# Loading x in two blocks by quarters, filling four tiles together, and adding the forgetting mask on VectorE

## The edit

x comes in two blocks of 512 tokens, the first in four parts of two blocks of k each, the second in two parts. The first weights come in four parts of two blocks of k, issued by ScalarE instead of SyncE. Splits into high and low parts follow the parts. TensorE fills the first four value tiles together, part by part, each in its own bank, in place of one tile after the other. The warm-up ahead of them is 28 matmuls long instead of 42. The mask of the forgetting scores is no longer a matmul: VectorE adds it in PSUM in the operation that also takes the row maximum.

```diff
-WARM = 42
+WARM = 28
+XB = 512
+NXB = SEQ // XB
+X_PARTS = (4, 2)
+W_PARTS = 4
+def part_rows(parts, part):
+    return slice(KD // parts * part, KD // parts * (part + 1))
...
-            def load_x(i):
-                sp.dma_start(x_raw[:, :, xcols(i)], io["x_all"][i]).then_inc(x_loaded[i], 16)
+            def load_x(i, part):
+                rows = part_rows(X_PARTS[i], part)
+                sp.dma_start(x_raw[:, rows, xcols(i)], io["x_all"][i][:, rows, :]).then_inc(x_loaded[i][part], 16)
...
-            load_x(0)
-            for half in range(2):
-                rows = slice(KH * half, KH * half + KH)
-                wide = chunk_cols(0)
-                sp.dma_start(w_raw["R0"][:, rows, 0:wide], w_cat[:, wide * KH * half:wide * KH * (half + 1)].rearrange(
-                    "p (k e) -> p k e", k=KH)).then_inc(w_half[half], 16)
-            load_x(1)
-            load_x(2)
+            for i in range(NXB):
+                for part in range(X_PARTS[i]):
+                    load_x(i, part)
             sp.dma_start(pos[:], io["pos"]).then_inc(pos_loaded, 16)
-            load_x(3)
...
+            def first_tiles():
+                hi, lo, wide = w_hi["R0"], w_lo["R0"], chunk_cols(0)
+                for part in range(W_PARTS):
+                    rows = part_rows(W_PARTS, part)
+                    for t in range(XB // P):
+                        for k in range(rows.start, rows.stop):
+                            if t == 0:
+                                pe.wait_ge(hlo_done, k + 1)
+                                pe.wait_ge(wlo_first, part + 1)
+                            for m, (h, w) in enumerate(((hT_hi, hi), (hT_hi, lo), (hT_lo, hi))):
+                                mm = pe.matmul(bank[:, fill_bank(t), 0:wide], h[:, k, t * P:t * P + P], w[:, k, 0:wide],
+                                               start=(k == 0 and m == 0), stop=(k == KD - 1 and m == 2))
+                        if part == W_PARTS - 1:
+                            mm.then_inc(fill_ready, 1)
...
-                            pe.matmul(out, identb[:], mask[:, 512 * half:512 * half + 512], start=True, stop=False,
-                                      skip_group_check=True)
-                            pe.matmul(out, pick_p[:, 2 * p + hh, :], c_hl[:, 512 * half:512 * half + 512], start=False,
+                            pe.matmul(out, pick_p[:, 2 * p + hh, :], c_hl[:, 512 * half:512 * half + 512], start=True,
                                       stop=False, skip_group_check=True)
...
+            wide = chunk_cols(0)
+            for part in range(W_PARTS):
+                rows = part_rows(W_PARTS, part)
+                act.dma_start(w_raw["R0"][:, rows, 0:wide], io["w_cat"][:, wide * rows.start:wide * rows.stop].rearrange(
+                    "p (k e) -> p k e", k=KD // W_PARTS)).then_inc(w_part[part], 16)
             act.wait_ge(consts, 3)
             act.activation(sq_s[:, 0, :], neghalf[:], ACT.Copy)
-            x_split(0)
-            for half in range(2):
-                rows = slice(KH * half, KH * half + KH)
-                act.wait_ge(w_half[half], 16)
+            for part in range(W_PARTS):
+                x_split(0, part)
+                rows = part_rows(W_PARTS, part)
+                act.wait_ge(w_part[part], 16)
                 act.activation(w_hi["R0"][:, rows, :], w_raw["R0"][:, rows, :], ACT.Copy).then_inc(whi_first, 1)
...
-                    dve.tensor_reduce(rowmax[:, h:h + 1], flat(bank[:, SC + 2 * hh:SC + 2 * hh + 2, :]), AX.X, ALU.max
-                                      ).then_inc(max_done, 1)
+                    s = flat(bank[:, SC + 2 * hh:SC + 2 * hh + 2, :])
+                    dve.tensor_tensor_reduce(out=s, in0=s, in1=mask[:, 0:SEQ], scale=1.0, scalar=LOWEST, op0=ALU.add, op1=ALU.max,
+                                             accum_out=rowmax[:, h:h + 1]).then_inc(max_done, 1)
```

More of the change, by code:

```diff
@@ L27 @@
 MASKED = -(2.0 ** 100)
+LOWEST = -(2.0 ** 120)
 D, SEQ, DS, PAST, H, HD = 1024, 1024, 16, 2048, 8, 64
@@ L378, in build @@
         xm_loaded, small_loaded, pos_loaded = sem("xm_loaded"), sem("small_loaded"), sem("pos_loaded")
-        x_loaded = [sem(f"x_loaded{i}") for i in range(NX)]
+        x_loaded = [[sem(f"x_loaded{i}_{part}") for part in range(X_PARTS[i])] for i in range(NXB)]
         w_loaded = {name: sem(f"w_loaded{name}") for name in w_raw}
@@ L383, in build @@
         xn_loaded, mine_moved, warm = [sem(f"xn_loaded{i}") for i in range(XSLOTS)], sem("mine_moved"), sem("warm")
-        w_half = [sem(f"w_half{i}") for i in range(2)]
+        w_part = [sem(f"w_part{i}") for i in range(W_PARTS)]
         g_loaded, r_moved, summed, low_added = sem("g_loaded"), sem("r_moved"), sem("summed"), sem("low_added")
@@ L464, in xcols @@
         def xcols(i):
-            return slice(XP * i, XP * i + XP)
+            return slice(XB * i, XB * i + XB)
         def is_sb(p):
@@ L670, in fill @@
                     t = FILLS[n][2]
+                    if n < XB // P:
+                        if n == 0:
+                            first_tiles()
+                        return
                     for k in range(KD):
[L672 to L675, removed]
+                        if FILLS[n][1] == 0 and t == XB // P:
+                            pe.wait_ge(hlo_done, KD + k + 1)
                         for m, (h, w) in enumerate(((hT_hi, hi), (hT_hi, lo), (hT_lo, hi))):
@@ L921, in x_squares, with x_split @@
                     act.activation(x, x, ACT.Square, scale=D ** -0.5, accum_out=x_ms[:, t:t + 1]).then_inc(sq_done, 1)
-            def x_split(i):
-                if i == 0:
+            def x_split(i, part):
+                if i == 0 and part == 0:
                     act.wait_ge(g_loaded, 16)
-                act.wait_ge(x_loaded[i], 16)
-                for k in range(KD):
+                act.wait_ge(x_loaded[i][part], 16)
+                rows = part_rows(X_PARTS[i], part)
+                for k in range(rows.start, rows.stop):
                     act.activation(hT_hi[:, k, xcols(i)], x_raw[:, k, xcols(i)], ACT.Copy, scale=g_col[:, k:k + 1]).then_inc(hhi_done, 1)
@@ L1110, in s_sum @@
                                ).then_inc(ysq_done, 1)
+            wide = chunk_cols(0)
[3 more added lines that the diff above has]
+                    "p (k e) -> p k e", k=KD // W_PARTS)).then_inc(w_part[part], 16)
             act.wait_ge(consts, 3)
             act.activation(sq_s[:, 0, :], neghalf[:], ACT.Copy)
-            x_split(0)
-            for half in range(2):
-                rows = slice(KH * half, KH * half + KH)
-                act.wait_ge(w_half[half], 16)
+            for part in range(W_PARTS):
+                x_split(0, part)
+                rows = part_rows(W_PARTS, part)
+                act.wait_ge(w_part[part], 16)
                 act.activation(w_hi["R0"][:, rows, :], w_raw["R0"][:, rows, :], ACT.Copy).then_inc(whi_first, 1)
-            for i in range(1, NX):
-                x_split(i)
+            for part in range(X_PARTS[1]):
+                x_split(1, part)
             split(K_CHUNK[0])
@@ L1480, in s_end @@
                                          op1=ALU.mult).then_inc(y_done, 1)
[L1483 to L1486, removed]
+            for part in range(W_PARTS):
+                x_split(0, part)
+                rows = part_rows(W_PARTS, part)
+                dve.wait_ge(whi_first, part + 1)
                 dve.tensor_tensor(w_lo["R0"][:, rows, :], w_raw["R0"][:, rows, :], w_hi["R0"][:, rows, :].bitcast(F32), ALU.subtract
                                   ).then_inc(wlo_first, 1)
-            for i in range(1, NX):
-                x_split(i)
+            for part in range(X_PARTS[1]):
+                x_split(1, part)
             split(K_CHUNK[0])
@@ L1641, in core_inputs @@
         "x_mine": tiled(mine.T),
-        "x_all": np.stack([tiled(x[XP * i:XP * i + XP].T) for i in range(NX)]),
+        "x_all": np.stack([tiled(x[XB * i:XB * i + XB].T) for i in range(NXB)]),
         "x_nat": x.reshape(NT, P, D),
```

## The computation

```python
u = jnp.einsum("btd,de->bte", rmsnorm(x, norm_g), w_in)     # 1024 -> 4104
# forgetting attention, with c the cumulated log of the forget gate
s = jnp.einsum("bqhd,bkhd->bhqk", q, k) * (HEAD_DIM ** -0.5)
bias = cq[..., None] - ck[..., None, :]
mask = k_pos[None, :] <= q_pos[:, None]
p = jax.nn.softmax(jnp.where(mask, s + bias, -jnp.inf), axis=-1)
o = jnp.einsum("bhqk,bkhd->bqhd", p, v)
```

## Baseline

| | before |
|---|---|
| time, median of 3 runs (lowest to highest) | 346.58 us (346.37 to 346.72) |
| the profiled execution's own time | 346.18 us |
| its span, slowest core | 344.4 us |
| spans of the 8 cores | 341.6 to 344.4 us |
| TensorE matmul busy | 333.7 us (97%) |
| VectorE busy | 157.7 us (46%) |
| ScalarE busy | 119.1 us (35%) |
| bytes moved by DMA | 50.73 MB, 147 GB/s in the mean |
| granted TensorE clock, by core | 0.994 to 0.999 |

### Its profile

One profiled execution on the slowest core, in us unless ns is written; L12 is line 12 of the kernel. 1 busy time (PEld: TensorE's weight loads), 2 busy tenths in 40 slices (PEclk: granted clock), 3 DMA queues, 4 the chain that ended last, 5 costly groups with the idle time before them and its releaser, 6 DMA issues.

```text
span 344.4 us, 6520 instructions; the slowest of 8 cores (341.6 to 344.4 us)
## 1 busy us (share of the span) xinstructions
PE 333.7 (97%) x2792; PEld 299.1 (87%) x2792; DVE 157.7 (46%) x291; ACT 119.1 (35%) x220; POOL 28.8 (8%) x53
## 2 busy tenths in 40 slices
PE   8999999999989999999999999999999999999993
PEld 8899898998887997998896889989969978999762
DVE  0684845548730523314413338419417463764144
ACT  1685883243311610220200354423205251611121
POOL 8100444000000000000000000120000000300000
PEclk9999999999999999999999999999999999999998
DMA  5979862494210025305003588750007957990002
GB/s 153 291 238 295 293 227 78 167 273 156 78 46 2 2 75 171 122 10 236 3 0 124 176 313 266 256 152 2 0 2 209 309 216 230 295 352 6 2 0 69
DMA packets 17390, 50.73 MB, mean 147 GB/s; under 512 B 3705, under 2 KB 11001, under 8 KB 13258
## 3 DMA queue, kind: packets, MB, share of 16 engines
q1 hardware_dynamic: 17218, 50.06, 44.6%
q10 hardware_dynamic: 144, 0.26, 0.2%
HBM read 48.54 MB, written 1.77 MB: 146 GB/s over the span
## 4 chain that ended last, share of the span: by engine, by line
PE 79%; DMA 6%; SPq 5%; issue 3%; ACT 2%; DVE 2%; POOL 1%; POOLq 0%; DVEq 0%; ACTq 0%
PE bank L686 24%; PE bank L677 20%; PE bank L661 10%; DMA x_nat<-in_x_nat 6%; PE bank L729 4%; PE bank L751 3%; PE bank L776 3%; PE bank L829 2%; PE bank L800 2%; PE bank L868 2%; SPq L520 2%; PE bank L667 2%; SPq L558 2%; PE bank L722 1%; PE bank L891 1%
## 5 line engine op out<-in xcount | busy, mean ns | idle before, releaser
L677 PE MATMUL bank<-w_hiR,hT_hi 128*128 128x256 f32 (+1 forms) x256 | 74.5, 291 | 1.7 <-DVE v_new L1223 0.9
L677 PE MATMUL bank<-w_hiR,hT_lo 128*128 128x256 f32 (+1 forms) x256 | 72.1, 281 | 0.0
L677 PE MATMUL bank<-w_loR,hT_hi 128*128 128x256 f32 (+1 forms) x256 | 72.0, 281 | 0.0
L677 PEld LDWEIGHTS bank<-w_hiR,hT_hi 128*128 128x128 f32 x256 | 48.3, 189 | 4.5 <-issue 3.2
L686 PE MATMUL bank<-hT_hi,w_hiR 128*128 128x346 f32 (+1 forms) x144 | 48.3, 335 | 0.2 <-ACT v_nat L976 0.2
L677 PEld LDWEIGHTS bank<-w_loR,hT_hi 128*128 128x128 f32 x256 | 48.2, 188 | 0.0
L677 PEld LDWEIGHTS bank<-w_hiR,hT_lo 128*128 128x128 f32 x256 | 48.2, 188 | 0.0
L686 PE MATMUL bank<-hT_hi,w_loR 128*128 128x346 f32 (+1 forms) x144 | 46.4, 322 | 0.0
L686 PE MATMUL bank<-hT_lo,w_hiR 128*128 128x346 f32 (+1 forms) x144 | 46.2, 321 | 0.0
L1240 DVE TENSOR_TENSOR kT<-bank,scale_all 128x346 f32<-128x346 f32 (+1 forms) x24 | 12.2, 513 | 47.9 <-PE bank L686 46.3
L976 ACT ACTIVATE v_nat<-bank,x_rs 128x256 f32<-128x256 f32 x32 | 15.3, 477 | 49.5 <-PE bank L677 49.5
(11 more groups left out here) (222 smaller groups left out, 541.1 us busy)
## 6 DMA issues: line engine op xcount, KB each, us to landing
w_C<-in_w_cat SPq DMA_DIRECT2D x8, 1024.0 KB, 8.8
k_buf<-in_cache_k SPq DMA_DIRECT2D x8, 1024.0 KB, 7.2
v_buf<-in_cache_v SPq DMA_DIRECT2D x8, 1024.0 KB, 11.5
w_rawR<-in_w_cat SPq DMA_DIRECT2D x6, 1024.0 KB, 7.0
x_raw<-in_x_all SPq DMA_DIRECT2D x4, 1024.0 KB, 12.3
x_nat<-in_x_nat SPq DMA_DIRECT2D x8, 512.0 KB, 9.7
w_rawR<-in_w_cat SPq DMA_DIRECT2D x2, 528.0 KB, 10.2
w_rawC<-in_w_cat SPq DMA_DIRECT2D x1, 1024.0 KB, 6.0
```

The source lines that it names most:

```text
L677: mm = pe.matmul(bank[:, b, 0:wide], h[:, k, t * P:t * P + P], w[:, k, 0:wide], start=(k == 0 and m == 0), stop=(k == KD - 1 and m == 2))
```

## A guess before measuring

TensorE, busy 97% of the span, was taken to bound the kernel. From 346.6 us, 3.2 us for the front and 3.7 us for the mask were subtracted, giving 339.7 us, between 337 and 343.

## On the chip

The kernel now needs 0.62% less time.

The changed kernel takes 344.06 us (median of 15 runs) where the kernel before takes 346.43 us (15 runs): a ratio of 0.9938, 95% interval 0.9923 to 0.9952. It is faster, by 2.4 us where 6.9 us were forecast (339.7 us, between 337 and 343). The profiled execution has a span of 342.0 us on its slowest core (338.6 to 342.0 us over the cores; before 341.6 to 344.4).

What follows compares the result with a forecast made beforehand.

Steps and rivals of the forecast that it cites:

- The mask: Mask of the scores: sixteen matmuls of 512 columns leave TensorE, saving 3.7 us; VectorE's add and maximum should cost nothing.
- the front: Loads and first fills until all token norms are in: earlier TensorE start and earlier norms were to save 3.2 us.
- The start: First projection matmul, at 14.75 us before: first quarter of x split by about 10.5 us, gaining 4 us less stalls.
- the way to a slower kernel: First fills: late quarters idle TensorE, its clock falls and x_nat comes later, giving 348.5 us; chance of slower 0.05.
- The transfers: First 5.2 MB of loads: 2 KB pieces and two queues give about 300 GB/s for 250, norms 3 to 4 us sooner.
- The stalls: TensorE's waits between quarters of x and at its second block: about 1 us, taken off the start's 4 us.

## Looking back

### Why the prediction was wrong

**The main cause.** The mask gave about what was forecast, 3.3 us for 3.7; the front, from which 3.2 us were forecast, lost about 1.0 us. The largest part of that miss found here is the second queue: the first weights were put on it, and there they compete with the x that TensorE needs first. The first split of x then starts at 10.1 us (median of the cores) where the kernel before starts it at 8.6 us, though the piece is half as large. With the weights back on the one queue, each part behind its part of x, it starts at 6.9 us, no core's clock falls, and the kernel takes 341.92 us where the changed kernel on the same chip takes 343.75 us (ratios to the kernel before 0.9891, interval 0.9860 to 0.9922, and 0.9939, interval 0.9917 to 0.9960). An earlier run, whose chip granted lower clocks to all, gave one queue a ratio of 0.9867 (0.9836 to 0.9897). So 1.8 us of the front's miss of about 4.2 us are the second queue with its order of issue. Leaving out three quarters of the norms' data on top gives 1.5 us more (340.38 us, intervals overlapping), and about 0.9 us was not taken apart; stalls of TensorE were seen there.

The Trainium skill states in "DMA: Bandwidth & Descriptors", section "Issuing engines are not separate DMA queues", that transfers issued from different engines run on the same 16 DMA engines and interleave. The traces agree: with two queues the weights arrive without a wait on the core that was read and the third part of x is split at 16.3 us, with one queue at 12.9 us (medians of the cores).

**The mask: right.** The prediction put 3.7 us on sixteen matmuls that leave TensorE and nothing on VectorE. With the mask alone moved, the kernel took 343.57 us for 346.69 us, 3.1 us less; from the matmul that needs all token norms to the end, every core of the changed kernel is about 3.3 us shorter (292.2 to 288.9 us on the slowest). VectorE's operation went from 1220 to 1228 ns, with a read of 0.14 us behind it. The size was 0.4 us too large.

**The start: wrong in its time.** The first quarter was to be split by 10.5 us, for a gain of 4 us less 1 us of stalls. The first matmul came at 13.1 us in the median (14.3 before), so 1.2 us was gained at that point. The error is the arrival of x; with one queue the same arithmetic holds, and the first matmul comes at 10.6 us.

**The clock: named as the way to a slower kernel, and it came.** TensorE idled 1.8 to 3.1 us between the shortened warm-up (28 matmuls for 42) and its first fill, and on seven of eight cores its clock fell to 1.2 GHz, for 3.4 us on six of them. Half of 3.4 us is 1.7 us of work, more than the 1.2 us gained. The ninth fill, the first that needs a bank again, is reached at 38.3 us where it was 38.2 us. So the way to a slower front was named rightly, late quarters, idle time and a lower clock; the kernel as a whole was still faster, since the mask's 3.3 us outweigh it. With the warm-up of 42 matmuls put back the clock stays up in the first fills; that alone brought no more than 343.66 us (ratio 0.9904, 0.9884 to 0.9925), as four cores then waited for the norms instead.

The Trainium skill's page "TensorE: Matmul & The Clock Gate", Part 1, gives 1.2 GHz as the state of an array that has been idle and 2.4 GHz as that of a busy one. The trace agrees on the slowest core: a granted clock of 0.50 at 14 us, after 2.8 us without a matmul, and 1.00 again from 18 us on. One other core kept 2.4 GHz after 2.7 us without one.

**The transfers: the step that failed most.** Pieces of 2 KB and two queues were to raise 250 GB/s to 300, so that the second weights, and the second copy of x queued behind them from which the token norms are computed, would come 3 to 4 us sooner. From 2 to 24 us the cores moved 248 to 289 GB/s before and 256 to 285 GB/s after. The estimate took 269 GB/s as the rate of x in 1 KB pieces and 337 GB/s, seen while 4 KB rows came, as what larger pieces reach. But the 269 GB/s are the mean of 14 to 37 us, in which only 2.6 of the 6.2 MB moved on core 3 are x; the rest is larger rows and small transfers. While almost nothing but x came, in 1 KB pieces, the kernel before already moved 348 and 336 GB/s:

```profile
14.00:16.00 2.00, 1.25 (x10) 1.28 (x11) 1.77 (x2) 0.38 (x1) 0.00 (x0) 1.00 1.04 348
16.00:18.00 2.00, 2.00 (x18) 2.00 (x17) 0.88 (x3) 1.42 (x4) 0.00 (x0) 1.00 1.03 336
```

So 337 GB/s was not owed to the size of the piece. The packets' records agree: the median packet took 46 ns for 1 KB and 84 ns for 2 KB, but many took longer, and in sum x takes 219 to 229 us of DMA engine time in small pieces and 219 to 231 us in large ones (eight cores; 220 to 238 us in large pieces with one queue). The second weights came not sooner but 1.7 us later (28.6 to 30.3 us), and the chain behind them made the slowest core reach the matmul that needs all token norms at 53.13 us where it was 52.13 us. With a quarter of the norms' transfers and the warm-up of 42 matmuls both in place, the changed kernel fell to 341.62 us, a ratio of 0.9854 for 0.9938: without these two limits the front no longer loses.

**The stalls: too small.** About 1 us was allowed. Even with one queue and the norms out of the way, the tile after the first four waits 0.6 us for the second block of x and then runs at VectorE's pace, 2.2 us more on the core that was read. So 339.7 us was not reached even there: with one queue and only a quarter of the norms' data the kernel took 340.38 us.

What stays open is why the second weights come later with two queues. On the slowest core the sixteen steps of their landing lie between 23.3 and 32.3 us, before between 25.9 and 31.2 us: some DMA engines fall behind the others. With two queues and with one, on one chip, the middle of the sixteen steps comes at 24.5 and 25.9 us and the last at 29.9 and 28.4 us (medians of the cores): the late engines set the wait, not a lower rate. One queue removed the delay in the median (29.9 to 28.5 us, on one chip), and moving three small transfers off that queue did so too (28.8 us), at lowered clocks and without the changed kernel beside it. So the second queue, with the order of issue that came with it (no run separates the two), is shown as the cause of the late x, and only likely as that of the late second weights.

### What to carry to other kernels

Here a second queue added no transfer rate: from 2 to 24 us, with the DMA engines busy 0.87 of the time or more, the cores moved 280 GB/s with two queues and 274 with one (medians, one chip). It changed whose bytes came first, so what is needed first belongs alone, or in turn, at the head of one queue. When a warm-up is shortened to meet an earlier start, read from the trace that the start is really met on all cores: here about 2.6 us without a matmul (median of the cores) were followed by 3.4 us at half the clock on most, 1.7 us of work. A gain at the front is worth what the later of two chains allows, and each must be taken away in turn to see the other.

### What the runs showed of the hardware that was not expected

Larger pieces of the same load gave nothing: x took 219 to 229 us of DMA engine time in pieces of 1 KB and 219 to 231 us in pieces of 2 KB, at 248 to 289 GB/s from 2 to 24 us in both.

The clock did not fall after the same idle time on every core: one core of the changed kernel kept 2.4 GHz after 2.7 us without a matmul, while with the mask alone moved three cores fell to 1.2 GHz after 1.8 to 1.9 us, for 3.4 us each. These three have three of the longest spans of that run, 341.6 to 342.0 us for 338.6 to 340.0 us of the other five, so part of what the mask gave on its own was lost to it.
